# Norm quarters in two banks, high parts made by ScalarE, and a new order around the second 128 tokens

**Profiler page.** The page is one execution under the profiler, slowest core; times in us unless marked ns, Lnnn a source line. Parts: engine busy times, 40 slices in busy tenths (PEclk is TensorE's granted clock), DMA queues, the critical chain, the costliest instruction groups (busy, mean ns, idle before and its releaser), DMA issues.

```text
span 2097.3 us, 25790 instructions
## 1 busy us (share of the span) xinstructions
PE 1965.8 (94%) x9584; PEld 1436.6 (68%) x9584; DVE 1375.9 (66%) x2173; ACT 848.5 (40%) x1127; POOL 63.8 (3%) x95
## 2 busy tenths in 40 slices
PE   3899999998999899989999999998899989889998
PEld 2788777777888688777777788776544447764443
DVE  6889776767888798877776889776411146642112
ACT  2334554665343533464564533565200035420000
POOL 0000000000000000000000000011000001000000
PEclk9999999999999999999999999999999989999999
DMA  9999554435898699744444799763899996369997
GB/s 396 371 368 379 191 186 147 156 137 226 333 372 319 258 367 376 299 159 175 155 147 171 277 367 381 216 245 113 314 421 421 421 355 245 125 228 421 421 421 323
DMA packets 98191, 597.86 MB, mean 285 GB/s; under 512 B 20256, under 2 KB 23712, under 8 KB 27424
## 3 DMA queue, kind: packets, MB, share of 16 engines
q1 hardware_dynamic: 91616, 585.18, 71.4%
q10 hardware_dynamic: 6464, 11.14, 1.6%
HBM read 595.20 MB, written 1.09 MB: 284 GB/s over the span
## 4 chain that ended last, share of the span: by engine, by line
PE 75%; DVE 10%; DMA 7%; ACT 4%; issue 3%; POOL 1%; SPq 0%; ACTq 0%; DVEq 0%; POOLq 0%
PE gu L2718 12%; PE acc L2323 11%; PE acc L2327 10%; PE acc L2326 10%; PE tr L2718 7%; PE gu L2323 5%; PE gu L2327 5%; PE gu L2326 5%; DMA proj<-ada_stream 5%; DVE w_lo L1368 3%; PE acc L2718 3%; PE tr L2466 3%; DVE tf L2188 2%; PE acc L2362 1%; DMA more_proj<-wstream 1%
## 5 line engine op out<-in xcount | busy, mean ns | idle before, releaser
L1368 DVE TENSOR_TENSOR w_lo<-stage,w_hi 128x2048 fp32r<-128x2048 f32 x231 | 528.0, 2290 | 83.1 <-ACT w_hi L702 82.8
L702 ACT ACTIVATE w_hi<-stage 128x2048 fp32r<-128x2048 f32 x232 | 442.6, 1913 | 210.0 <-PE acc L2327 204.2
L1433 DVE SCALAR_TENSOR_TENSOR proj<-proj,c_row 128x1024 f32<-128x1024 f32 x240 | 292.2, 1221 | 47.6 <-DMA proj<-ada_stream 36.4
L2323 PE MATMUL acc<-w_hi,hT_hi 128*128 128x512 f32 x672 | 276.6, 412 | 4.4 <-DVE hT_lo L2197 2.4
L2327 PE MATMUL acc<-w_hi,hT_lo 128*128 128x512 f32 x672 | 264.5, 394 | 0.0
L2326 PE MATMUL acc<-w_lo,hT_hi 128*128 128x512 f32 x672 | 263.7, 392 | 0.0
L2323 PE MATMUL gu<-w_hi,hT_hi 128*128 128x512 f32 x640 | 254.5, 398 | 7.7 <-DVE pair L1505 6.5
L2327 PE MATMUL gu<-w_hi,hT_lo 128*128 128x512 f32 x640 | 250.7, 392 | 0.0
L2326 PE MATMUL gu<-w_lo,hT_hi 128*128 128x512 f32 x640 | 250.3, 391 | 0.0
L2323 PE MATMUL acc<-w_hi,yT_hi 128*128 128x512 f32 (+1 forms) x460 | 181.0, 393 | 2.8 <-ACT proj L1148 2.7
L2327 PE MATMUL acc<-w_hi,yT_lo 128*128 128x512 f32 (+1 forms) x460 | 178.8, 389 | 0.0
(11 more groups left out here) (263 smaller groups left out, 2543.7 us busy)
## 6 DMA issues: line engine op xcount, KB each, us to landing
stage<-wstream SPq DMA_DIRECT2D x312, 1024.0 KB, 5.9
proj<-ada_stream SPq DMA_DIRECT2D x120, 1024.0 KB, 7.7
w_raw<-wstream SPq DMA_DIRECT2D x72, 1024.0 KB, 19.4
z_mix<-wstream SPq DMA_DIRECT2D x12, 1024.0 KB, 16.9
more_yT<-wstream SPq DMA_DIRECT2D x12, 1024.0 KB, 18.2
more_prob<-wstream SPq DMA_DIRECT2D x12, 1024.0 KB, 17.4
more_proj<-wstream SPq DMA_DIRECT2D x12, 1024.0 KB, 18.5
tok<-gate_rows SPq DMA_DIRECT2D x10, 512.0 KB, 4.6
```

What stands on the lines that cost most here:

```text
L702: act.activation(w_hi[:, n % PARTS, :], stage[:, n % STAGES, :], ACT.Copy).then_inc(hi_ready, 1)
L1368: dve.tensor_tensor(w_lo[:, n % PARTS, :], stage[:, n % STAGES, :], w_hi[:, n % PARTS, :].bitcast(F32), ALU.subtract).then_inc(chunk_ready, 1)
L1433: ins = dve.scalar_tensor_tensor(w, w, 1.0, c_row[:], ALU.mult, ALU.mult, accum_out=dst)
L2323: ins = pe.matmul(dst, l_hi, r_hi, start=start, stop=False, skip_group_check=True)
```

**Timings so far.**

| what | value |
|---|---|
| median of 3 runs | 2095.22 us (2092.66 to 2100.53) |
| profiled execution: time, span | 2099.1 us, 2097.3 us |
| TensorE matmul busy | 1965.8 us (94%) |
| VectorE busy | 1375.9 us (66%) |
| ScalarE busy | 848.5 us (40%) |
| TensorE idle before the norm's transposes, ended by the normed rows (`tok`) | 54.2 us in 18 waits, the longest 29.5 us |
| TensorE idle before the first matmuls, ended by `hT_hi` | 11.0 us in 7 waits |

**Reference program.**

```
def modulate(x, g_pre, shift, scale):
    return rms_norm(x, g_pre) * (1 + scale) + shift

def residual_add(x, y, g_post, gate, res_w):
    return x + res_w * (1 + gate) * rms_norm(y, g_post)

def first_block(...):
    for l in range(DEPTH):                      # DEPTH = 2
        h = modulate(x, ...); x = residual_add(x, swiglu(h, ...), ...)
        h = modulate(x, ...); x = residual_add(x, token_mixer(h, ...), ...)
        h = modulate(x, ...); x = residual_add(x, swiglu(h, ...), ...)
    return x                                    # then second_block: attention and a mixture of experts, twice
```

**Patch.** The four transposes of a quarter go into two banks, two in each: even quarters into the two banks of `tr`, odd ones into those of `gu`. ScalarE makes the high part straight from PSUM with the scale and shift in the instruction, in four instructions of 128 columns, first from bank 0, then from bank 1; VectorE makes `tf` from bank 1 first, then from bank 0. TensorE starts on a quarter's matmuls when half of its high part is there, and makes the transposes of the next quarter between the high and the low matmuls of this one. For sublayers 1 to 6 the residual of token tile 1 is cut into halves: its last matmuls go half by half, VectorE's products and ScalarE's squares take opposite halves, and its sum stands behind quarter 0's low part and ahead of the weight half and quarter 1. The router's logits move from `gu` to `acc`.

```diff
+            def second_square(b, k):
+                act.wait_ge(rs_req, resid_request(b, 1) - 1)
+                act.wait_ge(pe_used, b["n"] + PARTS)
+                act.activation(both[:, 1, :], acc[:, 3, :], ACT.Square, scale=D ** -0.5,
+                               accum_out=ss[:, NT + 9:NT + 10]).then_inc(acc_read, 1)
+                act.wait_ge(row_read, k + 1)
+                act.activation(both[:, 0, :], acc[:, 2, :], ACT.Square, scale=D ** -0.5,
+                               accum_out=ss[:, NT + 1:NT + 2]).then_inc(rs_req, 1)
...
                     def high(r):
                         t, half = r // 2, r % 2
-                        act.wait_ge(tf_ready, b["tf"] + r + 1)
-                        act.activation(hT_hi[:, 4 * half:4 * half + 4, t * P:(t + 1) * P],
-                                       tf[:, (b["tf"] + r) % 2, :].rearrange("p (c s) -> p c s", c=4),
-                                       ACT.Copy).then_inc(th_ready, 1)
+                        for two in range(2):
+                            act.wait_ge(pair_read if two else turn_half, 4 * k + r + 1)
+                            for j in range(2):
+                                c = 4 * half + 2 * two + j
+                                ins = act.activation(hT_hi[:, c, t * P:(t + 1) * P],
+                                                     turned_pair(r)[:, two, j * P:(j + 1) * P], ACT.Identity,
+                                                     scale=mod[:, 3 * k + 1, c:c + 1], bias=mod[:, 3 * k, c:c + 1])
+                            ins.then_inc(th_ready if two else hi_two, 1)
...
+                    elif k and k <= 6:
+                        mean_square(norm_request(b, k, 0), 0, row_halves(0), NT * (k - 1) + 1)
+                        hi_half(b["n"] + 1, 0)
+                        half_by_root(b, k, 0, 0)
+                        second_square(plan[at - 1][1], k - 1)
+                        high(0)
+                        half_by_root(b, k, 0, 1)
+                        hi_half(b["n"] + 1, 1)
+                        mean_square(norm_request(b, k, 1), 1, row_halves(1), NT * (k - 1) + 2)
+                        high(1)
+                        by_root(b, k, 1)
...
+            def second_gated(k, b, h):
...
+                dve.tensor_tensor(tok[:, 0, c], acc[:, 2 + h, :], tok[:, 0, c],
+                                  ALU.mult).then_inc(dve_up if h else row_read, 1)
+
+            def second_sum(k, b):
+                dve.wait_ge(rs_done, resid_request(b, 1))
+                for h in range(2):
+                    c = slice(512 * h, 512 * h + 512)
+                    dve.wait_ge(dve_up, ups) if h else dve.wait_ge(row_read, k + 1)
+                    dve.scalar_tensor_tensor(x[:, 1, c], tok[:, 0, c], rs[:, NT + 1:NT + 2], x[:, 1, c],
+                                             ALU.mult, ALU.add).then_inc(x_ready if h else x_part, 1)
...
-                        for j in range(4):
-                            c = 4 * (r % 2) + j
-                            ins = dve.tensor_scalar(tf[:, (b["tf"] + r) % 2, j * P:(j + 1) * P],
-                                                    tr[:, (b["u"] + r) % 2, j * P:(j + 1) * P],
-                                                    mod[:, 3 * k + 1, c:c + 1], mod[:, 3 * k, c:c + 1], ALU.mult, ALU.add)
-                        ins.then_inc(tf_ready, 1)
+                        for two in (1, 0):
+                            if two == 0:
+                                dve.wait_ge(hi_two, 4 * k + r + 1)
+                            for j in range(2):
+                                c, at = 4 * (r % 2) + 2 * two + j, (2 * two + j) * P
+                                ins = dve.tensor_scalar(tf[:, (b["tf"] + r) % 2, at:at + P],
+                                                        turned_pair(r)[:, two, j * P:(j + 1) * P],
+                                                        mod[:, 3 * k + 1, c:c + 1], mod[:, 3 * k, c:c + 1],
+                                                        ALU.mult, ALU.add)
+                            ins.then_inc(pair_read if two else tf_ready, 1)
...
-                    if k and chunks and k < 3 * DEPTH + 2:
+                    if k and chunks and k <= 6:
+                        second_gated(k - 1, plan[at - 1][1], 0)
                         lo_half(b["n"] + 1, 0, split_norms.index(k) + 1)
+                        second_gated(k - 1, plan[at - 1][1], 1)
                     scaled(0)
...
+                    elif k <= 6:
+                        rest(0)
+                        second_sum(k - 1, plan[at - 1][1])
+                        lo_half(b["n"] + 1, 1, 0)
+                        scaled(1)
+                        rest(1)
+                        scaled(2)
+                        rest(2)
...
                         for k in range(4):
+                            if k == 0:
+                                pe.wait_ge(hi_two, 4 * k_norm + r + 1)
+                            elif k == 2:
+                                pe.wait_ge(th_ready, b["th"] - 3 + r)
...
+                        if r < 3:
+                            norm_round(norm, r + 1)
                         pe.wait_ge(tr_free, b["u"] - 1 + r)
...
-                        if t == 0:
-                            norm_round(b["u"] - 4, b["tf"] - 4, 2 + part, b["src"] - 4)
...
-                row_part(last, 1, (0, 1), of(end_hi, end_lo), True).then_inc(pe_used, 1)
+                last_rows(last, 1, of(end_hi, end_lo)).then_inc(pe_used, 1)
...
-                    for r in range(3 if step[1] == 0 else 2 if step[1] < 3 * DEPTH or (step[1] - 3 * DEPTH) % 2 == 0 else 4):
-                        norm_round(b["u"], b["tf"], r, b["src"])
+                    norm = b
+                    for r in range(3 if step[1] == 0 else 1 if step[1] in split_norms else 4):
+                        norm_round(norm, r)
```

More of the change, by code:

```diff
@@ L427, in build @@
         half_done = sem("half_done")
+        last_half = sem("last_half")
+        row_read = sem("row_read")
+        turn_half = sem("turn_half")
+        pair_read = sem("pair_read")
+        hi_two = sem("hi_two")
+        first_mod = sem("first_mod")
         s_full = sem("s_full")
@@ L522, in norm_request, with turned_pair @@
             return b["req"] - NT + 2 * t + 2 if 1 <= k <= 6 else b["req"] + t + 1
+        def turned_pair(r):
+            return gu if r % 2 else tr
         def resid_request(b, t):
@@ L760, in row_halves, with gated_square @@
                 return [x[:, t, 512 * h:512 * h + 512] for h in range(2)]
[L762 to L767, removed]
+            def gated_square(b, k):
+                mean_square(resid_request(b, 0), NT, [acc[:, h, :] for h in range(2)], read=acc_read, full=halves_done(k))
+            def second_square(b, k):
[6 more added lines that the diff above has]
+                               accum_out=ss[:, NT + 1:NT + 2]).then_inc(rs_req, 1)
             def take_hi(b, rounds, dst, plain, width=512):
@@ L1267, in mixer, with half_by_root @@
                 hi(n0 + MIX_CHUNKS + 1)
+            def half_by_root(b, k, t, half):
+                act.wait_ge(rs_done, norm_request(b, k, t))
+                c = slice(512 * half, 512 * half + 512)
+                act.activation(tok[:, 1 - t, c], x[:, t, c], ACT.Copy, scale=rs[:, t:t + 1]).then_inc(src_ready, 1)
             def by_root(b, k, t):
-                act.wait_ge(rs_done, norm_request(b, k, t))
                 for half in range(2):
-                    c = slice(512 * half, 512 * half + 512)
-                    act.activation(tok[:, 1 - t, c], x[:, t, c], ACT.Copy, scale=rs[:, t:t + 1]).then_inc(src_ready, 1)
+                    half_by_root(b, k, t, half)
             act.wait_ge(ld, 16 * N_LD)
@@ L1305, in _ @@
                         by_root(b, k, 0)
-                        if k <= 6:
-                            gated_square(plan[at - 1][1], k - 1, 1)
                         high(0)
@@ L1313, in _ @@
                     else:
+                        act.wait_ge(first_mod, 1)
                         high(0)
@@ L1331, in _ @@
                 elif kind == "resid" and step[1] < 6:
-                    gated_square(b, step[1], 0)
+                    gated_square(b, step[1])
                 elif kind == "heads":
@@ L1344, in _ @@
                     act.wait_ge(logits_made, step[1] + 1)
-                    act.activation(logit_exp, gu[0:EXP, 1, 0:S], ACT.Exp, scale=-1.0).then_inc(th_ready, 1)
+                    act.activation(logit_exp, acc[0:EXP, 3, 0:S], ACT.Exp, scale=-1.0).then_inc(th_ready, 1)
                     for j in range(8):
@@ L1491, in factors @@
                     own(ins)
-                if k:
-                    dve.nop().then_inc(gate_made, 1)
+                dve.nop().then_inc(gate_made if k else first_mod, 1)
             def ffn(b, k, nb):
@@ L2142, in mixer @@
                     lo(n0 + MIX_CHUNKS + s_ - SLOT_HEADS)
+            def second_gated(k, b, h):
+                nonlocal ups
```

(74 more changed lines are left out.)

**After the run.** The edit hardly moved the run time (+0.39%).

| | before | after |
|---|---|---|
| median, this comparison (16 runs each) | 2094.18 us (2088.66 to 2100.53) | 2102.51 us (2099.48 to 2108.61) |
| ratio | | 1.0039, 95% interval 1.0028 to 1.0051 |
| profiled execution: time, span | 2099.1 us, 2097.3 us | 2108.6 us, 2106.8 us |
| TensorE, VectorE, ScalarE busy | 1965.8, 1375.9, 848.5 us | 1967.6, 1377.7, 881.4 us |

The kernel became 8.3 us slower; by the interval of the ratio, 5.9 to 10.7 us. The single profiled executions lie 9.5 us apart, and both took longer than the median of their kernel, so single stages must be compared over several profiles.

A forecast was written before the change was run, and what follows sets the result against it. TensorE, busy 94% of the span, was taken as the bound; gains of 5 us (norms 1 to 6) and 1.5 us (norm 8), less 0.5 us (norms 7 and 9), gave 2095 - 6 = 2089 us, within 2079 to 2098 us.

The forecast's parts named there:

- norms 1 to 6: Each of these six norms was to gain 0.3 to 1.2 us, about 0.8 in the middle, 5 us together.
- norm 8: This norm was said to have the same gap as norms 1 to 6 and to gain 1.5 us.
- The start of the norms: At the fourth norm TensorE's first high matmul comes about 1.1 us earlier; each norm's start gains 1.1 to 1.5 us.
- The slack: Fourth norm's end: VectorE's weight low part lasts until 714.65, TensorE wants that chunk at 714.98, only 0.33 us later.
- Norms 7 and 9: At these two norms VectorE's scaling now waits for ScalarE, losing 0.5 us in the sum.
- ScalarE's price: High parts: four 128-column instructions, about 0.36 us each, some 1.4 us a quarter in place of 0.63 us.
- The way to the other side: ScalarE's longer quarters delay VectorE's tail 1.5 us in nine norms, about 2108 us; slower by over 0.5% had chance 0.11.

**Why the prediction was wrong.**

The prediction was 2089 us, 6 us faster; the kernel became 8.3 us slower (5.9 to 10.7 us). Two terms of its sum failed: 5 us of gain for norms 1 to 6 (counted from 0), where 0.1 us was measured, and 1.5 us of gain for norm 8, which became 3.0 us longer. The measured 2102.5 us lies above the range of 2079 to 2098 us; that the time stayed within 0.5% of the kernel before, the likeliest outcome by the chances (0.58), came about with the wrong sign.

The main cause is the new order: it turns each quarter only one quarter ahead of its matmuls, and in norms 1 to 6 that costs as much as the shorter way to the high parts brings. Put alone on the kernel before (the transposes of quarters 2 and 3 moved, nothing else), it made the kernel about 25 us slower (ratio 1.0119, 1.0084 to 1.0153), 2.8 to 3.2 us in each of the norms 1 to 6 and 8 against the profile of the kernel before. What it costs is VectorE's wait for the transposes. VectorE's scaling of quarters 2 and 3 at the fourth norm (norm 3), in the kernel before, with the order alone, and with the whole change:

```profile
706.48 1.36 DVE L2188 TENSOR_SCALAR tf<-tr,mod 128x128 f32<-128x128 f32 x4 [0.23 <-PE tr L2339]
709.69 1.36 DVE L2188 TENSOR_SCALAR tf<-tr,mod 128x128 f32<-128x128 f32 x4 [0.45 <-PE tr L2339]
```

```profile
714.80 1.37 DVE L2188 TENSOR_SCALAR tf<-tr,mod 128x128 f32<-128x128 f32 x4 [2.06 <-PE tr L2339]
719.48 1.37 DVE L2188 TENSOR_SCALAR tf<-tr,mod 128x128 f32<-128x128 f32 x4 [1.92 <-PE tr L2339]
```

```profile
713.04 1.36 DVE L2246 TENSOR_SCALAR tf<-tr,mod 128x128 f32<-128x128 f32 x4 [1.01 <-PE tr L2413]
716.33 1.54 DVE L2246 TENSOR_SCALAR tf<-gu,mod 128x128 f32<-128x128 f32 x4 [0.99 <-PE gu L2413]
```

The whole change saves VectorE a part of its waits for ScalarE in this norm (1.40 us before, 0.88 us now), but makes it wait longer for these two sets of transposes. VectorE's waits in this norm add up to 2.88 us, after 2.42 us before, and its last row comes no earlier. In norm 8 the order took away more than the shorter way gave back, and a lower clock added to it.

- **The start of the norms: right.** It was forecast that TensorE's first high matmul comes about 1.1 us earlier, because ScalarE takes it straight from PSUM. At the fourth norm it came 1.26 us earlier (2.34 us after the matmuls ahead of the norm, instead of 3.60 us), and 0.9 to 1.0 us earlier in the four other profiles.
- **Norms 1 to 6: mis-sized, 0.1 us for 5 us.** The prediction saw that VectorE's work is no shorter and that its last weight low part leaves a slack of only 0.33 us, and then counted 0.8 us for each norm all the same. The measured low part started 15.07 us into the fourth norm, after 15.10 us before, and TensorE, ahead of it now, waits 0.84 us for it. In all five profiles with the change in these norms, TensorE's last wait in each of them is for a weight low part, 0.7 to 2.3 us. The slack was the bound, and the middle of a range from 0.3 to 1.2 us was not. Norms 2 to 6 gained nothing or lost up to 0.3 us. Norm 1 gained 0.9 us, but not at the same clock: quarter 1's matmuls ran at a granted clock of 0.66 to 0.70 in the three old profiles and at 1.00 in all new ones. The same stretch of norm 1 in the kernel before and in the kernel after (length, TensorE's busy us, granted clock, DMA share, GB/s):

```profile
246.45:250.37 3.92, 3.92 (x18) 0.66 0.83 265
```

```profile
246.30:249.51 3.21, 3.15 (x17) 1.00 0.73 255
```

  In norm 4 the old form took 18.13 us where this clock was low (0.69) and 16.70 us where it was 1.00; the new form takes 17.3 us at 1.00, so at the same clock it is 0.6 us longer. For norm 1 there is no old profile at 1.00. The sum of 0.1 us has the luck of the clock in it.
- **Putting back one transpose doesn't mend it.** With quarter 3 turned early again and all else new the kernel took 2104.48 us (1.0042, 1.0027 to 1.0058). ScalarE made a weight high part of 1.91 us first, and VectorE stood still for 1.17 us waiting for the quarter. So the end of these norms is bound by two engines' lists, and not by TensorE's order alone. All quarters in the old order, with the rest of the change, was not run for norms 1 to 6.
- **Norm 8: the step that failed with its sign.** The prediction gave it 1.5 us of gain, because it "has the same gap". But it gets only a part of the change: the residual of its second token tile is not cut into halves, so the new order and the new high parts come alone. TensorE's first high matmul comes 1.65 us earlier there (7.31 us into the norm instead of 8.96 us); then TensorE waits 1.6 us for a weight low part, and quarter 1's matmuls come after 15.15 us, 0.2 us earlier than before. Behind them VectorE waits 2.0 to 4.1 us for quarter 2's transposes. Measured: 27.05 us on average instead of 24.08 us, 3.0 us longer. About 1.5 us of that is the order: where quarter 1's matmuls ran at a clock of 1.00 the norm took 25.63 us, and with the old order at norm 8 alone it took 25.06 us with 1.9 us of those matmuls at 0.50, an estimated 24.1 us at 1.00. The rest is the clock: it was 0.50 to 0.68 in that stretch in three of four profiles, which made the stretch 1.4 to 2.8 us longer than at 1.00.
- **Norms 7 and 9: right in mechanism.** Forecast was 0.5 us lost for the two, because VectorE's scaling waits for ScalarE. Each is 0.41 us longer, in all five profiles with the new form. In the kernel after, VectorE's timeline at norm 7 shows the wait:

```profile
1481.44 0.72 DVE L2246 TENSOR_SCALAR tf<-tr,mod 128x128 f32<-128x128 f32 x2
1483.07 0.73 DVE L2246 TENSOR_SCALAR tf<-tr,mod 128x128 f32<-128x128 f32 x2 [0.91 <-ACT hT_hi L1315]
```

- **Norm 0: left out of the sum.** The same wait stands there, and longer, because ScalarE makes a whole weight chunk's high part first. VectorE at norm 0 of the kernel after:

```profile
33.67 0.73 DVE L2246 TENSOR_SCALAR tf<-tr,mod 128x128 f32<-128x128 f32 x2 [0.15 <-DVE mod L1520]
36.20 0.73 DVE L2246 TENSOR_SCALAR tf<-tr,mod 128x128 f32<-128x128 f32 x2 [1.80 <-ACT hT_hi L1315]
```

  Norm 0 is 1.2 us longer (means of five and four profiles, with ranges that touch).
- **Why VectorE must wait at all.** In the kernel's order VectorE reads bank 1 first and bank 0 only when ScalarE has left it. The Trainium skill, PSUM — Partial Sum Buffer, section PSUM bank collisions raise a hardware error, says that two engines must not read the same bank on the same partitions at the same time. No run here tried that.
- **ScalarE's price: too low.** It was taken as 0.36 us an instruction, from one with a scale alone; with scale and shift it was 0.455 us. The Trainium skill, ScalarE: Activation LUTs, section What ACT_TABLE_LOAD costs, gives about 93 ns for each operand that is a column; the trace agrees, with 455 against 360 ns. All these instructions took ScalarE 63.3 us instead of 25.3 us; VectorE's new wait for them, before the second half of its scaling, came to 5.7 us in 9 waits over the run.
- **The way to the other side.** It was forecast as 1.5 us in each of nine norms, by ScalarE's longer quarters, 2108 us. The direction was right, the place was not: four norms carry 4.9 us, the other six nothing.

What stays open: the norms account for 4.8 of the 8.3 us (5.9 to 10.7). The other 3.5 us are not located. The feed-forward stages behind norms 0 and 2 differ by up to 7 us between profiles of kernels that are the same there, so a few profiles cannot show a loss of this size. The 4.8 us are means that hold the chance of the clock, too. The late landing of the last modulation slice, which stood out in the first two profiles (14.9 and 12.5 us against 11.0 and 10.5 us), is not the cause: with the store behind it made cheaper the landings fell to 7.0 to 8.2 us with and without the change, and the gap was still 0.30%, or 6.3 us (4.3 to 10.0 us by the ten runs of each). The kernels with the change in norms 1 to 6 alone (1.0010, 0.9996 to 1.0024) and in norms 0, 7, 8 and 9 alone (1.0012, 0.9998 to 1.0027) do not place it either.

**What to carry to other kernels.**

When a chain across engines gets shorter, look at whether the same change also moves its start: the lead of the transposes was worth 3 us a norm in the kernel before, and the shorter chain was paid for with it. If the row that ends the stage has 0.33 us of slack and does not move, the gain is at most 0.33 us, however early the stage starts. Before the lengths of one stage are compared, look at the granted clock in both. A second reader of the same data on another engine is not free work beside the first one, where the two must take turns at the banks; the wait comes out on the engine that had no time to spare.

**What the runs showed of the hardware that was not expected.**

- A store of 4 KB as 1024 single elements took 13.9 us to land (median of ten), and as 128 rows of eight elements 6.5 us. The 1 MB slice issued just ahead of it landed after 6.9 to 12.5 us at one place and 7.7 to 14.9 us at another with the single elements (seven profiles), and after 7.0 to 8.2 us with the rows (two profiles). The kernel before took 0.14% less with the rows, which is not clear of noise (0.9968 to 1.0005).
- The granted clock in the same stretch of work differs between profiles: in norm 8 of the changed kernel, quarter 1's matmuls, behind a wait of 1.6 us, took 3.32 us at 1.00 and 6.14 us at 0.50. With the old order at norm 8 and all else of the change, 1.9 us of matmuls behind two waits of 1.46 and 1.02 us ran at 1.2 GHz (0.50), and in the kernel before at 2.4 GHz (1.00).
- A stage of computation repeats from profile to profile where its clock does (norms 7 and 9: 13.62 to 13.63 us in five profiles, norm 1: 17.30 to 17.34 us) and differs by 1.4 to 2.7 us where it does not (norm 4 before: 16.70 and 18.13 us; norm 8 after: 25.63 to 28.34 us). Stages with heavy DMA traffic differ by up to 7 us; there a change of a few microseconds can't be read from single profiles.
